# Hybrid decoder step on eight cores: residual of step 8 in eight buffers, cache pieces in six, norm products grouped, and the columns of x's root by transfers

**Profile.** How to read it: one execution, slowest core, us unless ns; L and a number is a source line. 1 busy time by engine, 2 the same in 40 slices (tenths; PEclk the granted TensorE clock), 3 DMA queues, 4 the chain that set the end, 5 groups by cost and what they waited for, 6 DMA issues and landing times.

```text
span 2052.9 us, 36167 instructions; the slowest of 8 cores (2029.5 to 2052.9 us)
## 1 busy us (share of the span) xinstructions
PE 1795.5 (87%) x11560; PEld 877.6 (43%) x11777; DVE 1081.4 (53%) x1541; ACT 889.7 (43%) x1252; POOL 602.2 (29%) x635
## 2 busy tenths in 40 slices
PE   5466768775999999999999999999999999988997
PEld 1132333442445444544554455445544554444443
DVE  3885775552446644653465347534753575355213
ACT  4675554732255225532543254325432543264111
POOL 4774641222333131323123312331343122011000
PEclk8678888998999999999999999999999999999998
DMA  7694576627686563355337534663466346532444
GB/s 164 136 229 107 109 134 180 124 52 159 180 180 165 195 180 115 114 196 180 112 117 231 181 109 119 231 182 107 124 231 180 107 119 217 159 87 73 145 134 145
DMA packets 150054, 308.35 MB, mean 150 GB/s; under 512 B 20160, under 2 KB 23104, under 8 KB 149520
## 3 DMA queue, kind: packets, MB, share of 16 engines
q1 hardware_dynamic: 133568, 258.84, 41.5%
q0 software_dynamic: 16304, 47.20, 12.6%
HBM read 293.47 MB, written 57.32 MB: 171 GB/s over the span
## 4 chain that ended last, share of the span: by engine, by line
PE 67%; DVE 13%; issue 7%; DMA 6%; ACT 4%; POOL 2%; DVEq 1%; ACTq 0%; SPq 0%; POOLq 0%
PE psum L937 27%; PE psum L798 11%; PE psum L700 10%; PE psum L848 5%; DVE mem_w L1504 3%; PE psum L774 3%; PE psum L697 2%; PE psum L744 2%; DMA mem_kv<-ckT 2%; DMA mem_g<-xs 1%; DMA mem_r<-xs 1%; DVE mem_w L1526 1%; DVE mem_o L1504 1%; DVE mem_g L1661 1%; DVE mem_q L1772 1%
## 5 line engine op out<-in xcount | busy, mean ns | idle before, releaser
L937 PE MATMUL psum<-mem_g,mem_r 128*128 128x512 bf16 x2753 | 619.6, 379 | 10.1 <-DVE mem_g L1680 7.5
L937 PEld LDWEIGHTS psum<-mem_g,mem_r 128*128 128x128 bf16 x2816 | 274.5, 98 | 340.8 <-issue 8.9
L798 PE MATMUL psum<-mem_g,mem_r 128*128 128x512 bf16 x1323 | 326.6, 379 | 21.3 <-DVE mem_g L1661 12.0
L1756 DVE TENSOR_TENSOR mem_g<-mem_q,psum 128x512 bf16<-128x512 f32 x176 | 120.8, 686 | 424.2 <-PE psum L937 336.9
L1340 ACT ACTIVATE mem_q<-psum 128x512 f32<-128x512 f32 x176 | 105.1, 597 | 464.9 <-PE psum L937 386.5
L1398 ACT ACTIVATE mem_g<-psum 128x1024 bf16<-128x1024 f32 x224 | 226.9, 1019 | 120.3 <-PE psum L744 110.6
L2056 POOL TENSOR_TENSOR mem_m<-mem_g 128x512 bf16<-128x512 f32 x56 | 73.0, 1304 | 475.0 <-DVE mem_g L1661 467.1
L700 PE MATMUL psum<-xn,mem_r 128*128 128x512 bf16 x797 | 186.6, 379 | 6.5 <-ACT mem_x L1217 5.6
L798 PEld LDWEIGHTS psum<-mem_g,mem_r 128*128 128x128 bf16 x1408 | 123.7, 97 | 155.9 <-issue 20.7
L848 PE MATMUL psum<-mem_q,mem_o 128*128 128x512 bf16 x498 | 121.0, 385 | 27.9 <-DVE mem_g L1675 17.1
L1504 DVE SCALAR_TENSOR_TENSOR mem_w<-mem_m,par,mem_w 128x512 f32<-128x512 f32 x144 | 130.9, 910 | 19.8 <-POOL mem_w L1897 9.7
(11 more groups left out here) (258 smaller groups left out, 2551.4 us busy)
## 6 DMA issues: line engine op xcount, KB each, us to landing
mem_r<-wf_s SPq DMA_DIRECT2D x506, 256.0 KB, 2.7
mem_r<-wi_s SPq DMA_DIRECT2D x130, 256.0 KB, 3.0
mem_r<-xs SPq DMA_DIRECT2D x38, 512.0 KB, 11.3
mem_g<-xs SPq DMA_DIRECT2D x56, 256.0 KB, 4.8
mem_x<-xs SPq DMA_DIRECT2D x26, 512.0 KB, 5.0
o_y<-mem_g SPq DMA_DIRECT2D x48, 256.0 KB, 3.6
wf_s<-w_ffn POOLq DMA_DIRECT2D x22, 512.0 KB, 13.5
mem_kv<-Vscr SPq DMA_DIRECT2D x12, 768.0 KB, 4.8
```

Of the source, the lines that this page charges most:

```text
L798: m = pe.matmul(bank(dbank(n, d)), lhsT=ring[:, slot_of(n, k), j, :], rhs=hmid[:, f, :], start=(f == 0), stop=(f == NFF - 1))
L937: m = pe.matmul(bank(gu_bank(n, f, w)), lhsT=ring[:, slot_of(n, k), kc, :], rhs=xn2[:, kc, :], start=(kc == 0), stop=(kc == 7))
L1756: dve.tensor_tensor(out=hmid[:, f, :], in0=sg[f % 2], in1=bank(gu_bank(n, f, "u")), op=ALU.mult).then_inc(*dve_ffn.on(n, "h", f))
```

**Old kernel.**

- time, median of 3 runs: 2056.04 us
- profiled execution, its own time: 2054.49 us
- its span on the slowest core (cores 2029.5 to 2052.9): 2052.9 us
- PE busy: 1795.5 us, 87%
- DVE / ACT / POOL busy: 1081.4 / 889.7 / 602.2 us
- mean granted TensorE clock, by core: 0.952 to 0.958
- PE's share of the chain that ended last: 67%

**Computes.**

```python
def reference(...):
    ...
        xn = rmsnorm(xp, norm_mix[l])
        u, gate, q, k, v = project_in(xn, w_in[l])          # xn @ w_in, split in five
        y_lru, c_new, h_last = lru_group(u, gate, zeros, zeros, *lru_args)   # conv, gates, scan, * gelu(gate)
        y_att = prompt_attention(q, k, v)                    # windows (128,1), (512,4), (2048,16)
        xp = xp + merge_groups(y_lru, y_att, out_norm_lru[l], out_norm_attn[l], w_out[l])
        xp = xp + swiglu(rmsnorm(xp, norm_ffn[l]), w_gate[l], w_up[l], w_down[l])
        ...
        # the same layer for 32 x 4 sample tokens: keys and values from cache_k, cache_v (2048 rows) and new ones
        xn = rmsnorm(xs, norm_mix[l])
        u, gate, q, k, v = project_in(xn, w_in[l])
        y_lru, c_new, h_last = lru_group(u, gate, state_conv[l], state_lru[l], *lru_args)
        y_att = dilated_attention_block(q, k_ext, v_ext, q_pos)
        ...
    y_prompt = rmsnorm(xp, norm_final)
    y_sample = rmsnorm(xs, norm_final)
```

**Change tried.** Step 8's residual gets eight buffers of its own instead of four used twice, all its transfers are asked for after the ring's tile 19, and the ring no longer loads the tiles of q 3 and k 3 (they are read from the resident weights). The cast pieces of the FFN weights move with them. Cache pieces get six pairs of buffers, and GpSimd issues them two ahead. The sample's gates and new scores come earlier in step 4, and u 3 is evacuated ahead of conv 0. x1s and x2s are issued in groups of two to four. From step 10 on, four transfers of 128 values each from one partition of the root to a column of rv_sb stand in for the four products and the copy. The diff, cut (the reading sides use the six cache buffers as well):

```diff
--- before.py
+++ after.py
@@
...
 FCAST = [(0, 4), (4, 11), (11, 16), (16, 22)]
-FCASTS = {0: (0, 1), 1: (1, 2), 2: (2, 4), 4: (4, 5), 5: (5, 6), 6: (6, 7), 7: (7, 9), 8: (9, 12), 9: (12, 16)}
+FCASTS = {0: (0, 1), 1: (1, 2), 2: (2, 4), 4: (4, 5), 5: (5, 6), 6: (6, 7), 7: (7, 9), 8: (9, 12), 9: (12, 14)}
 
@@
...
         xres = [view(mem_g, 16384 + 2048 * i, [128, SUB]) for i in range(4)]
+        xres8 = [view(mem_g, o, [128, SUB]) for o in (16384, 18432, 20480, 32768, 24576, 26624, 28672, 30720)]
         y_st = [view(mem_g, 16384 + 8192 + 2048 * i, [128, SUB]) for i in range(4)]
@@
...
         gate_i = view(mem_q, 8192, [128, 4, SUB])
-        kpc = [view(mem_kv, 20480 + 4096 * i, [128, 2, 512], BF16) for i in range(4)]
-        vpc = [view(mem_kv, 20480 + 4096 * i + 2048, [128, 2, 512], BF16) for i in range(4)]
+        kpc = [view(mem_kv, o, [128, 2, 512], BF16) for o in (20480, 24576, 28672, 32768, 45056, 49152)]
+        vpc = [view(mem_kv, o, [128, 2, 512], BF16) for o in (22528, 26624, 30720, 34816, 47104, 36864)]
 
@@
...
         def xres_of(n, d):
-            return xres_end[d] if n == LAST else xres[d % 4]
+            return xres_end[d] if n == LAST else xres8[d] if n == 8 else xres[d % 4]
 
@@
...
         ring_in = slots("ring_in", RING)
-        kp_in, vp_in = slots("kp_in", 4), slots("vp_in", 4)
+        kp_in, vp_in = slots("kp_in", 6), slots("vp_in", 6)
+        rv_in = sig("rv_in", 16)
         smp_out, end_out = sig("smp_out", 16), sig("end_out", 16)
@@
...
         def tile_is(i):
             n, k = 8 + i // STEP, i % STEP
-            return 0 <= i and k < 86 and not (n == LAST and k < 20) and not (n == 8 and k < 12 and k not in (7, 11))
+            return 0 <= i and k < 86 and not (n == LAST and k < 20) and not (n == 8 and k < 12)
 
@@
...
                 sp.wait_ge(*dve_smp.at("ya", 1))
-            elif 5 <= n < 8:
+            elif n < 8:
                 sp.wait_ge(*pe_smp.at("pv", 15))
@@
...
                     sp.wait_ge(*wd_out[was % RING].at(was))
-            elif k == 7:
+            elif k == 12:
                 sp.wait_ge(*wi_out.at("g"))
@@
...
                 return
+            if n == 8:
+                if d == 0:
+                    sp.wait_ge(*pe_proj.at(9, "k", 2))
+                elif d == 4:
+                    sp.wait_ge(*dve_smp.at("xn2"))
+                sp.dma_start(out=xres_of(n, d), in_=xs[n, :, d, :]).then_inc(*xend_in[d].on(n, d))
+                return
             if d >= 4:
                 sp.wait_ge(*dve_mix.at(n, "x1", d - 4))
-            elif n > 8:
+            else:
                 sp.wait_ge(*pe_ffn.at(n - 1, "chunk", 7))
-            elif d == 0:
-                sp.wait_ge(*pe_proj.at(9, "k", 2))
             sp.dma_start(out=xres[d % 4], in_=xs[n, :, d, :]).then_inc(*xres_in[d % 4].on(n, d))
@@
...
                     sp_tile(sp, n, k)
-                if k == (14 if n == 8 else 7):
+                if n == 8 and k == 19:
+                    for d in range(8):
+                        sp_res(sp, n, d)
+                if n > 8 and k == 7:
                     for d in range(4):
@@
...
                         sp_y(sp, n - 1, 2 * d + 1)
-                    if d < 2:
+                    if d < 2 and n > 8:
                         sp_res(sp, n, 4 + 2 * d)
@@
...
 
+        def sp_rv(sp, n):
+            sp.wait_ge(*act_x.at(n, "r"))
+            sp.wait_ge(*act_proj.at(n - 1, "v", 3))
+            for blk in range(4):
+                sp.dma_start(out=rv_sb[:, blk:blk + 1], in_=rs_of(n)[0:1, blk * 128:(blk + 1) * 128], allow_slow_non_contiguous=True).then_inc(*rv_in.on(*((n,) if blk == 3 else (n, blk))))
+
         def sp_DB(sp, n):
...
                     sp.dma_start(out=wf_s[k - 20].rearrange("p (a b) -> p a b", b=128), in_=ring[:, slot_of(8, k), :, :]).then_inc(*wd_out[slot_of(8, k)].on(k))
+                    if k == 75:
+                        sp_rv(sp, n + 2)
                 return
...
                 sp_tile(sp, n, 64 + i)
+                if n + 2 <= LAST and i == 11:
+                    sp_rv(sp, n + 2)
                 if n == LAST - 1 and i == 19:
@@
...
                         sp_vstore(sp, n, j)
-                if n == 7:
-                    sp_vload(sp, 4)
             for i in range(4):
                 sp_x(sp, 9, i)
-            for n in (5, 6, 7):
+            for n in (4, 5, 6, 7):
                 sp_vload(sp, n)
@@
         def pe_rv(pe, n):
...
             pe.wait_ge(*act_x.at(n, "r"))
-            if n > 9:
-                pe.wait_ge(*act_mix.at(n - 1, "yl ln"))
-            elif n == 9:
+            if n == 9:
                 pe.wait_ge(*evacuated(9, "u", 3))
@@
...
                     pe.wait_ge(*dve_proj.at(9, "rv"))
+            elif n == 9 and kind in "qk":
+                w, k0 = wres, PLACE[kind] + j
+                pe.wait_ge(*act_att.at(8, "exp", NU - 1))
             else:
@@
...
             pe_group(pe, m, "u", 3)
-            pe_rv(pe, m)
             for j in range(4):
...
                 pe_out(pe, n, 2 * j)
-                if j > 0:
-                    pe_x1s(pe, n, 2 * j - 2)
                 pe_group(pe, m, "k", j)
                 pe_out(pe, n, 2 * j + 1)
-                if j > 0:
-                    pe_x1s(pe, n, 2 * j - 1)
+                if j == 2:
+                    for d in range(4):
+                        pe_x1s(pe, n, d)
             pe_group(pe, m, "v", 0)
-            pe_x1s(pe, n, 6)
-            pe_x1s(pe, n, 7)
+            for d in range(4, 8):
+                pe_x1s(pe, n, d)
             for j in range(1, 4):
@@
...
                         pe.wait_ge(*dve_mix.at(n, "xn2", 7))
-                        if n < LAST:
-                            pe.wait_ge(*dve_proj.at(n + 1, "rv"))
+                        if n == 8:
+                            pe.wait_ge(*dve_proj.at(9, "rv"))
+                        elif n < LAST:
+                            pe.wait_ge(*act_mix.at(n, "yl ln"))
                         if n == 8:
@@
...
                         pe_down(pe, n, 2 * c + 1, f0[u - 1], f0[u])
-                    done = {2: 0, 8: 1, 9: 2, 15: 3, 16: 4, 22: 5, 23: 6}
-                    if g in done:
-                        pe_x2s(pe, n, done[g])
+                    for d in {9: (0, 1, 2), 16: (3, 4), 23: (5, 6)}.get(g, ()):
+                        pe_x2s(pe, n, d)
                 else:
@@
...
                 pe_rv(pe, n)
+                if n == 4:
+                    pe_smp_gates(pe)
+                    pe_smp_new(pe)
                 for j in range(3):
@@
...
                     p = 4 * (n - 4) + c
-                    if p == 0:
-                        pe_smp_gates(pe)
-                        pe_smp_new(pe)
                     if p == 1:
@@
...
                 act.wait_ge(*dve_proj.at(n - 1, "gm", 3))
-                act.wait_ge(*pe_x.at(n - 1, "rv"))
+                act.wait_ge(*(pe_x.at(9, "rv") if n == 10 else rv_in.at(n - 1)))
             act.activation(out=r, in_=bank(xbank(n)), func=AF.Ln, bias=eps_t[:, 0:1]).then_inc(*act_x.on(n, "ln"))
@@
...
         def act_v(act, n, j):
             act.wait_ge(*pe_proj.at(n, "v", j))
-            act.wait_ge(*dve_proj.at(n, "rv"))
+            act.wait_ge(*(dve_proj.at(n, "rv") if n <= 9 else rv_in.at(n)))
             pb = bank(pbank(n, "v", j))
@@
...
                 act.activation(out=s_xq, in_=xs_s, func=AF.Square).then_inc(*act_smp.on("xq"))
+            if n == 4:
+                act.wait_ge(*pe_smp.at("qk new"))
+                act.activation(out=En[0:16, :], in_=bank(7)[0:16, 384:512], func=AF.Exp, scale=0.125).then_inc(*act_smp.on("E new"))
             act_ucb(act, n, 0)
...
                 act_tanh(act, n, c)
-                if n == 4 and c == 0:
-                    act.wait_ge(*pe_smp.at("qk new"))
-                    act.activation(out=En[0:16, :], in_=bank(7)[0:16, 384:512], func=AF.Exp, scale=0.125).then_inc(*act_smp.on("E new"))
                 if n == 4 and c == 2:
@@
...
             dve_u(dve, n, 2)
+            dve_u(dve, n, 3)
             dve_conv(dve, n, 0)
-            dve_u(dve, n, 3)
             if n >= 4:
                 dve_rv(dve, n)
+            if n == 4:
+                dve_smp_new(dve)
             dve_conv(dve, n, 1)
@@
...
                 dve_w(dve, n, c)
-                if n == 4 and c == 0:
-                    dve_smp_new(dve)
                 if 4 <= n < 8 and 1 <= c <= 2:
@@
...
         def dve_x1(dve, n, d):
-            dve.wait_ge(*(xend_in[d].at(n, d) if n == LAST else xres_in[d % 4].at(n, d)))
+            dve.wait_ge(*(xend_in[d].at(n, d) if n in (8, LAST) else xres_in[d % 4].at(n, d)))
             dve.wait_ge(*pe_mix.at(n, "out", d))
@@
...
                 dve_u(dve, m, 3)
-                dve_rv(dve, m)
                 dve_q(dve, m, 0)
@@
...
         def pool_piece(pool, p):
-            if p >= 4:
-                pool.wait_ge(*pe_smp.at("pv", p - 4))
```

(29 more changed lines are left out.)

**Predicted.** From the eleventh slice on TensorE was taken to bound the kernel, with gaps in the halo steps and step 8. Terms 17 + 10 + 5 + 4 + 6 = 42 us gave 2014; 2021 us was expected, between 2003 and 2041.

**After the run.** The edit saved 2.3% of the run time.

The changed kernel takes 2009.78 us (median, 2009.23 to 2011.06) beside 2056.04 us for the kernel before (2053.95 to 2058.2): 46.3 us less, a ratio of 0.9773 with a 95% interval of 0.9758 to 0.9789. Executions in which cores ran at a visibly lower clock throughout (2226 us and the like) are left out of these and all later times.

The account below looks back on a forecast made before the run.

Parts of the forecast that it names:

- The sample's gates and new scores: Step 4: asking for the sample's new scores earlier was to gain 5 of the 10.8 us wait.
- engines that take turns: Whole kernel: sums of closed waits come out too large where engines take turns, so the likeliest time was put at 2021.
- a load of V before step 8's attention: Ahead of step 8's attention: the extra load of V may give back a few us.
- both together 17 us: Step 8: eight residual buffers asked for at the stage's start close waits for x1 and first ring tiles, 17 of 22.9 us.
- the late pieces waited behind the cast pieces: Step 8: the later four residual pieces were asked for only after x1 freed a buffer, behind the cast pieces; 24.72 us transfer.
- The cache pieces: Three halo steps: issue two ahead removes 18.2 us of waiting, part returns as another wait, so 10 us gained.
- u 3 ahead of conv 0: Evacuating u 3 first gains 4 of 10.5 us in five waits, since conv 0 starts later by that evacuation.
- The root's columns: Six steps bound by TensorE: removing four products, 1.03 us of the chain, gains 6 us; the ring's eight tiles hide transfers.
- the way to the slower side: Root's tiny transfers hold the ring 5 us in six steps and halo steps lose their gain: near 2069 us.

**Why the prediction was right, and where its terms were off.**

The forecast was 2021 us with a range of 2003 to 2041, and it held a result within 2% for the likeliest (0.61) against one faster by more (0.35); measured were 2009.8 us beside 2056.0 before, 46.3 us or 2.3% less. The direction and the range held; the likelier of the two cases did not come. The sum of its terms, 42 us or 2014, was nearer than the 2021 us put after it, which gave back 7 us for engines that take turns and for a load of V before step 8's attention. Some time was given back, in stretches where no cause was run alone: the way from step 8's gates to its attention grew by 1.3 us, that from the start to step 4 by 1.3, and the GU and DB stages of steps 9 to 14 with the AC stage of the last step by 2.0. That the sum came so near owes something to luck, as one term was half of what was measured and another about double.

**Main cause.** The largest part is step 8 between its attention and GU. Its residual came through four buffers used twice, and the late four transfers were asked for beside the cast pieces; now all eight have a buffer and are asked for ahead. With the residual in four buffers again and all else of the change kept, the kernel took 2024.5 us, so the eight buffers are worth 14.7 us by the times and 12.5 by the ratios to the kernel before run beside each. Another 4.8 us (23.1 to 18.3, median of the cores) lie ahead of x1 (product plus residual), where a tile of v's weights had waited for its ring slot until the products of q 3 ended; q 3 and k 3 are now read from the resident weights. No run put those tiles back alone, so this part is argued: PE waited 3.7 to 5.8 us for that tile on all eight cores before and not at all after, and the stretch was 18.3 us on all cores in every kernel that kept them away. The forecast gave both together 17 us, of 22.9 us of waiting; measured are 17.3 to 19.5. From x1 to GU the kernel with four buffers again took 35.0 us (median of the cores), the kernel before 40.3; to what the 5 us between them belong (the order of the ring's tiles, the times of the casts) was not run.

**How the residual's wait came about.** The forecast said that the late pieces waited behind the cast pieces. A late request was needed for that, and so were the cast pieces beside it. With four buffers the late four transfers cost VectorE 19.3 us on one core and 3.8 us on another, with the same order of requests. With four buffers and the cast pieces held back until the last x1, the stretch from x1 to GU took 26.5 to 27.3 us on all cores, as with eight buffers. But then TensorE waited 2.5 to 7.1 us for a weight tile in GU, and the kernel took 2018.4 and 2018.7 us (two executions): the casts had only moved to where they held up the next stage, and of the kernels run only the one that asks for the residual ahead of them kept the gain. The Trainium skill's page "DMA: Bandwidth & Descriptors", under "Queues, rings and completion order", says that each DMA engine takes turns between the queues that have work for it; the runs agree with a sharing of this kind, as the late transfers of 256 KB took a median of 17.2 us on one core beside the casts and 3.0 us on another with the casts held back, and those of the changed kernel, asked for ahead, 5.1 us. With four buffers the spared cores were the four that came to the stage first (first x1 at 435.6 to 437.8 us of their own time, the others at 439.6 to 441.7), and the kernel before shows the same order; why a lag of a few us costs some 13 more stays open.

**The clock.** The sum took the waits and no more. In the two stretches of step 8 PE was busy 44.8 us before and 40.6 us after with about the same products, the granted clock being 0.87 and 0.78 before and 1.00 and 0.91 after. Eight products that followed the 5.8 us wait took 3.57 us at a granted clock of 0.50, those without a wait ahead of them 1.73 at 1.00: 1.2 and 2.4 GHz. The Trainium skill's page "TensorE: Matmul & The Clock Gate", under "What's actually happening", says that TensorE falls to 1.2 GHz after a time of idling; the trace agrees. So closing a wait of TensorE here gave back the wait and some of the work behind it.

**The sample's gates and new scores.** The forecast gave them 5 of a wait of 10.8 us, half of what they were worth. Put back in their old place they cost 11.3 us by the times and 9.7 by the ratios, with 10.4 us of waiting back and step 4 longer by 10.7. The wait came once, and the work at its end took VectorE 0.27 us, which stood in its order behind the prompt's work; with it earlier, a wait of 2.9 us for the mask came up in step 4, but TensorE's clock was granted at 0.95 in that step instead of 0.83 and its products took about 3 us less, so all of the wait was gain. The forecast counted half of the wait, and there was nothing to take off.

**The cache pieces.** The forecast gave them 10 of 18.2 us of waiting. With four pairs again the kernel took 5.8 us more by the times and 4.3 by the ratios, whose intervals overlap a little, with 14.3 us of waiting for pieces back. The reason given (the halo step is a loop, and part comes back as another wait) was right, and the share that comes back is larger: with six pairs TensorE waits 12.6 us for VectorE's mask of the sample's scores, with four 3.1. Steps 5 and 6 keep their length of about 40 us with either number of buffers; only step 7 was shortened, from 43.8 to 39.9.

**u 3 ahead of conv 0.** Given 4 us. Steps 5 to 7 together took 127.1 us before, 123.8 with four pairs of cache buffers in the changed kernel, and 120.4 in the changed kernel; the 3.3 us between the first two are what is left for it and for the pieces' issue ahead of other GpSimd work. It was not run alone. The forecast's reason for counting less than half of the wait, that conv 0 starts later, fits the traces: in steps 4 to 7 TensorE waits 5.8 us for ScalarE's copy of the conv's output, where it did not before, and as long with each of the other parts that were put back.

**The root's columns.** Given 6 us for six steps; the six stretches from attention to x1 lost 6.6 us, and putting the norm products back one by one, the other change in these stretches, moved the time by nothing (2009.4 us). The 1.03 us that the forecast read is that of step 9's four products, which stay; the same products of the later steps take as long. The 24 small transfers landed 2.0 to 3.5 us after their issue. TensorE's waits for tiles of the ring in steps 9 to 14 came to 2.6 us in all on the changed kernel's slowest core, so the 5 us a step that the forecast named as the way to the slower side did not come about. They were not nothing, though: the stretches from the first x1 of a step to the next step's attention, steps 9 to 14 together, took 698.5 to 701.3 us on the five cores with such waits and 696.7 to 696.9 us on the three without (697.3 to 700.0 before). Whether the small transfers make these waits is not shown; in the kernel with four residual buffers, which has the same transfers, no core had one.

**Times of the casts.** Not priced. With the old times the kernel took 2013.7 us, but the two ratios to the kernel before (0.9785 and 0.9773) have overlapping intervals. The attention stretch of step 8 was 3.7 us longer there, for a reason not found; it was about as long on three cores of the kernel with the new times and four residual buffers.

**What to carry to other kernels.**

A buffer used twice in a stage makes its second transfer a late request, and the price of that is set by what else is in the queues then: look at the time to landing beside the other issues of that moment, and ask for the data before the traffic instead of moving the traffic. A wait of TensorE in a step where all engines take turns was worth less than half of itself here (4.3 to 5.8 of 14.3 us), and one at the end of work that only began late was worth all of it (9.7 to 11.3 for 10.4): here the first recurred from step to step and the second came once. The same stretch took 26 to 42 us on the cores of one execution where transfers were late, and 27.0 to 27.3 us where they were asked for ahead; the slowest core sets the time, so a delay that half of the cores never see counts in full.

**What was not expected of the hardware.**

With the same instructions and the same order of requests, four late transfers of 256 KB delayed VectorE by 19.3 us on core 1 and by 3.8 us on core 4 of one execution, and the cores fell into two groups (26.1 to 29.8 and 40.2 to 41.9 us) with nothing between. And transfers of 512 bytes that turn a row of 128 values in one partition into a column over 128 partitions landed in 2.1 us (median of 24) on the queue that feeds the ring, with little waiting of TensorE for tiles behind them (2.6 us in six steps on the slowest core, none on three others).
